# Cross attention's order of work in a hybrid decoder: last rows turned earlier, logarithm table loaded earlier, memory values in halves

### What does this kernel compute?

```python
def rms_norm(x, g):
    y = x * lax.rsqrt(jnp.mean(x * x, axis=-1, keepdims=True) + 1e-6)
    return y * g

def memory_cross_attention(h, m, w_cq, w_ckv, qn, kn, w_co):   # 4 heads of 64
    q = rms_norm((h @ w_cq).reshape(B, S, X_HEADS, X_DH), qn)
    kv = (m @ w_ckv).reshape(B, M, 2, X_HEADS, X_DH)
    k = rms_norm(kv[:, :, 0], kn)
    v = kv[:, :, 1]
    logits = jnp.einsum('bshd,bmhd->bhsm', q, k) * (X_DH ** -0.5)
    p = jax.nn.softmax(logits, axis=-1)
    o = jnp.einsum('bhsm,bmhd->bshd', p, v).reshape(B, S, X_HEADS * X_DH)
    return o @ w_co

for l in range(2):                                             # S = 512, D = 1024, M = 256
    x = x + token_mixer(rms_norm(x, norm_mix[l])) @ w_out[l]
    x = x + memory_cross_attention(rms_norm(x, norm_x[l]), rms_norm(mem, norm_mem[l]), ...)
    x = x + hierarchical_moe(rms_norm(x, norm_ffn[l]), ...)    # 16 experts, two per token
```

### Which lines change?

Four edits to the order of the work. The last tile's rows are turned after the first half of the memory keys instead of after both halves. A logarithm of a constant is computed ahead of the first squares, so that its table is loaded there. The memory values go to bank 7, their first half is made before the logits and their second half after the first two tiles' logits; they are copied after the second tile's exponentials. The second tile's logits have banks 2 and 3 of their own, and the third tile's logits come before the first tile's values.

```diff
--- before.py
+++ after.py
@@ -1460,6 +1460,11 @@
                 return A[KINDS[q][0]][l:l + 1, 0:1].rearrange("o e (c p) n -> p (o e c) n", p=P)
 
             X_SUMS = [0, 1, 6]
+            V_BANK = 7
+
+            def CL_BANK(t):
+
+                return 2 if t == 1 else 4
             R_BANK = [4, 5, 6, 0]
 
             def GROUP(h):
@@ -1558,8 +1563,9 @@
                     for c in range(KD):
                         last = nc.tensor.matmul(ps[4][:, M * i:M * i + M], wckv[:, c, P * i:P * i + P], memT[:, c, :],
                                                 start=(c == 0), stop=(c == KD - 1))
+                    if i == 0:
+                        rows_turned(XM + NT - 1, 6)
                 last.then_inc(sN["cp_done"], 1)
-                rows_turned(XM + NT - 1, 6)
 
                 def head_sums(n):
                     pe.wait_ge(sN["sq_ready"], NORMS + n + 1)
@@ -1581,20 +1587,21 @@
                             last.then_inc(sN["cp_done"], 1)
                 head_sums(0)
                 head_sums(1)
-                for i in range(2):
+                def memory_values(i):
                     for c in range(KD):
-                        last = nc.tensor.matmul(ps[5][:, 256 * i:256 * i + 256], memT[:, c, P * i:P * i + P],
+                        last = nc.tensor.matmul(ps[V_BANK][:, 256 * i:256 * i + 256], memT[:, c, P * i:P * i + P],
                                                 wckv[:, c, 256:512], start=(c == 0), stop=(c == KD - 1))
                         if i == 0 and c == 1:
                             head_sums(2)
-                last.then_inc(sN["cp_done"], 1)
+                    if i:
+                        last.then_inc(sN["cp_done"], 1)
 
                 def logits(t):
-                    if t:
-                        pe.wait_ge(sN["c_exp"], t)
+                    if t >= 2:
+                        pe.wait_ge(sN["c_exp"], 2 * t - 3)
                     for h in range(XH):
                         r = pair_rows(h, XD)
-                        last = nc.tensor.matmul(ps[4 + h % 2][:, M * (h // 2):M * (h // 2) + M], cqT[r, h // 2, P * t:P * t + P],
+                        last = nc.tensor.matmul(ps[CL_BANK(t) + h % 2][:, M * (h // 2):M * (h // 2) + M], cqT[r, h // 2, P * t:P * t + P],
                                                 ckT[r, h // 2, :], start=True, stop=True)
                     last.then_inc(sN["cl_done"], 1)
 
@@ -1646,13 +1653,15 @@
                             last = nc.tensor.matmul(o, hT[:, c, P * t:P * t + P], wr[:, c, :], start=(c == 0), stop=(c == KD - 1))
                     last.then_inc(sN["r_done"], 1)
 
+                memory_values(0)
                 pe.wait_ge(sN["cn_done"], 3)
-                pe.wait_ge(sN["cp_out"], 1)
                 logits(0)
                 logits(1)
+                memory_values(1)
+                pe.wait_ge(sN["cp_out"], 1)
                 turn(0)
+                logits(2)
                 values(0)
-                logits(2)
                 turn(1)
                 co_project(0)
                 values(1)
@@ -1758,6 +1767,7 @@
                         act.wait_ge(sN["sum_done"], NORMS + n - 1)
                     do(nc.scalar.activation(sq[:, n % 2, :], src, ACT.Square), "sq_ready", wait=False)
 
+                nc.scalar.activation(small[:, 63:64], ones[:, 0:1], ACT.Ln)
                 for n in range(3):
                     head_squares(n, ps[(4, 2, 3)[n]])
                 for n in range(3):
@@ -1767,15 +1777,16 @@
                 for n in range(3):
                     act.wait_ge(ca_, lns - 2 + n)
                     do(nc.scalar.activation(wide[n], wide[n], ACT.Exp, scale=-0.5), "sums_root", wait=False)
-                act.wait_ge(sN["cp_done"], 4)
-                do(nc.scalar.activation(cv, ps[5].rearrange("p (i n) -> p i n", i=2), ACT.Copy), "cp_out", wait=False)
+                def memory_values():
+                    act.wait_ge(sN["cp_done"], 4)
+                    do(nc.scalar.activation(cv, ps[V_BANK].rearrange("p (i n) -> p i n", i=2), ACT.Copy), "cp_out", wait=False)
 
                 def exps(t):
                     act.wait_ge(sN["c_nm"], t + 1)
                     if t >= 2:
                         act.wait_ge(sN["c_pt"], t - 1)
                     for g in range(XH):
-                        last = nc.scalar.activation(clg[t % 2][:, g, :], ps[4 + g // 2][:, M * (g % 2):M * (g % 2) + M], ACT.Exp,
+                        last = nc.scalar.activation(clg[t % 2][:, g, :], ps[CL_BANK(t) + g // 2][:, M * (g % 2):M * (g % 2) + M], ACT.Exp,
                                                     bias=small[:, 20 + 4 * (t % 2) + g:21 + 4 * (t % 2) + g], scale=XD ** -0.5,
                                                     accum_out=small[:, 28 + 4 * (t % 2) + g:29 + 4 * (t % 2) + g])
                     last.then_inc(sN["c_exp"], 1)
@@ -1802,11 +1813,12 @@
                     nc.scalar.activation(wh[0][:, part(0, j), :], raw[0][:, part(0, j), :], ACT.Copy).then_inc(s_head[0], 1)
 
                 exps(0)
+                exps(1)
+                memory_values()
                 turned(0)
-                exps(1)
+                exps(2)
                 tile_output(0)
                 turned(1)
-                exps(2)
                 tile_output(1)
                 row_squares(0)
                 turned(2)
@@ -1883,7 +1895,8 @@
                 def row_max(t):
                     dve.wait_ge(sN["cl_done"], t + 1)
                     m = small[:, 20 + 4 * (t % 2):24 + 4 * (t % 2)]
-                    do(V.reduce_max(m, psw[:, 4 * 512:6 * 512].rearrange("p (h m) -> p h m", m=M), AX))
+                    at = 512 * CL_BANK(t)
+                    do(V.reduce_max(m, psw[:, at:at + 1024].rearrange("p (h m) -> p h m", m=M), AX))
                     do(V.tensor_scalar(m, m, -XD ** -0.5, None, ALU.mult), "c_nm")
 
                 def normalise(t):
@@ -1903,10 +1916,10 @@
                                        gains("gffn", 4 * q, 4), ALU.mult), "f_hT")
 
                 row_max(0)
+                row_max(1)
                 normalise(0)
-                row_max(1)
+                row_max(2)
                 normalise(1)
-                row_max(2)
                 add(0)
                 normalise(2)
                 row_max(3)
```

### Where does the old version spend its time?

How to read it: one execution, slowest core, us unless ns; L and a number is a source line. 1 busy time by engine, 2 the same in 40 slices (tenths; PEclk the granted TensorE clock), 3 DMA queues, 4 the chain that set the end, 5 groups by cost and what they waited for, 6 DMA issues and landing times.

```text
span 1510.7 us, 20256 instructions
## 1 busy us (share of the span) xinstructions
PE 1425.4 (94%) x6710; PEld 1037.1 (69%) x6710; DVE 1155.0 (76%) x1658; ACT 908.5 (60%) x1346; POOL 549.6 (36%) x240
## 2 busy tenths in 40 slices
PE   7999999998899999999799999999989899999996
PEld 4787465567577887777556864654766778887773
DVE  5797897333579999999758968963425899999996
ACT  5743355743557878788475533458235588778881
POOL 2432332060005655554542414311400166655544
PEclk9999999999989999999999999999999899999998
DMA  7342610413149999999651421105040599999994
GB/s 230 92 99 55 221 48 9 168 29 113 55 141 337 400 399 399 399 399 399 222 195 43 112 88 65 57 1 197 1 167 1 187 373 399 398 398 398 398 401 187
DMA packets 151483, 312.72 MB, mean 207 GB/s; under 512 B 33158, under 2 KB 46380, under 8 KB 151228
## 3 DMA queue, kind: packets, MB, share of 16 engines
q1 hardware_dynamic: 140300, 271.39, 49.7%
q0 software_dynamic: 6624, 24.12, 4.2%
q10 hardware_dynamic: 4496, 16.40, 2.7%
HBM read 287.76 MB, written 29.50 MB: 210 GB/s over the span
## 4 chain that ended last, share of the span: by engine, by line
PE 48%; DVE 23%; DMA 16%; issue 6%; ACT 6%; DVEq 1%; POOL 0%; SPq 0%; ACTq 0%; POOLq 0%
PE ps L709 13%; DMA arena<-in_w_down 10%; PE ps L727 7%; DVE rest_w_down L1434 7%; PE ps L1511 5%; DMA arena<-in_w_gate 4%; DVE rest_w_up L1434 3%; DVE rest_w_gate L1434 3%; PE ps L1533 3%; DVE xg_rest L1447 2%; PE ps L816 2%; PE ps L1627 2%; PE ps L730 2%; ACT head_w_down L1429 2%; PE ps L1646 1%
## 5 line engine op out<-in xcount | busy, mean ns | idle before, releaser
L2097 POOL TENSOR_TENSOR rest_w_down<-arena,head_w_down 128x2048 fp32r<-128x2048 f32 x30 | 188.9, 6296 | 194.5 <-ACT head_w_down L1429 194.5
L1434 DVE TENSOR_TENSOR rest_w_down<-arena,head_w_down 128x2048 fp32r<-128x2048 f32 x30 | 150.0, 5002 | 15.2 <-ACT head_w_down L1429 15.2
L1434 DVE TENSOR_TENSOR rest_w_gate<-arena,head_w_gate 128x2048 fp32r<-128x2048 f32 x64 | 145.8, 2279 | 0.1
L1434 DVE TENSOR_TENSOR rest_w_up<-arena,head_w_up 128x2048 fp32r<-128x2048 f32 x64 | 143.4, 2280 | 0.1
L1429 ACT ACTIVATE head_w_gate<-arena 128x2048 fp32r<-128x2048 f32 x60 | 114.8, 1919 | 41.4 <-DMA arena<-in_w_gate 41.4
L1429 ACT ACTIVATE head_w_down<-arena 128x2048 fp32r<-128x2048 f32 x60 | 115.2, 1926 | 37.8 <-DMA arena<-in_w_down 37.3
L1429 ACT ACTIVATE head_w_up<-arena 128x2048 fp32r<-128x2048 f32 x64 | 122.0, 1945 | 8.6 <-DMA arena<-in_w_up 8.6
L727 PE MATMUL ps<-hT,arena 128*128 128x512 f32 x224 | 107.7, 620 | 3.3 <-ACT arena L949 3.2
L1418 PE MATMUL ps<-head_w_gate,xg_head 128*128 128x512 f32 x256 | 104.3, 408 | 4.5 <-DVE xg_rest L1447 3.6
L1408 PE MATMUL ps<-head_w_down,he_head 128*128 128x512 f32 x240 | 99.6, 415 | 6.9 <-DVE rest_w_down L1434 4.4
L1420 PE MATMUL ps<-head_w_gate,xg_rest 128*128 128x512 f32 x256 | 100.2, 391 | 0.0
(11 more groups left out here) (380 smaller groups left out, 3514.2 us busy)
## 6 DMA issues: line engine op xcount, KB each, us to landing
arena<-in_w_gate SPq DMA_DIRECT2D x64, 1024.0 KB, 10.4
arena<-in_w_up SPq DMA_DIRECT2D x64, 1024.0 KB, 11.3
arena<-in_w_down SPq DMA_DIRECT2D x64, 1024.0 KB, 10.5
arena<-in_w_in SPq DMA_DIRECT2D x10, 1536.0 KB, 6.8
yrows<-yb ACTq DMA_DIRECT2D x30, 512.0 KB, 6.3
arena<-in_w_in SPq DMA_DIRECT2D x4, 2048.0 KB, 8.6
x<-in_x SPq DMA_DIRECT2D x8, 512.0 KB, 13.6
arena<-in_w_in SPq DMA_DIRECT2D x16, 256.0 KB, 4.7
```

Source lines behind the costliest of these rows:

```text
L1434: nc.vector.tensor_tensor(wl[q][:, c, :], raw[q][:, c, :], wh[q][:, c, :].bitcast(F32), ALU.subtract).then_inc(s_split[q], 1)
L2097: nc.gpsimd.tensor_tensor(wl[2][:, c, :], raw[2][:, c, :], wh[2][:, c, :].bitcast(F32), ALU.subtract)\
```

### How fast was the old version?

| | |
|---|---|
| time, median of 3 runs | 1521.34 us (1517.69 to 1522.93) |
| profiled execution: its own time, its span | 1513.06 us, 1510.7 us |
| TensorE matmul busy | 1425.4 us, 94% of the span |
| VectorE busy | 1155.0 us, 76% |
| ScalarE busy | 908.5 us, 60% |
| mean granted TensorE clock | 0.974 |
| chain that ended last: PE, DVE, DMA | 48%, 23%, 16% |

### Did it help?

The kernel now needs 0.79% less time.

The kernel after took 1508.96 us (median of 5 runs, 1503.71 to 1510.49) against 1519.08 us before (5 runs): ratio 0.9921, 95% interval 0.9898 to 0.9943. That is 10 us less where 5.6 were forecast.

What follows compares the result with a forecast made beforehand. No engine is full: a chain of short steps from output projection to expert router sets the time, once per layer. Saving 2 x (1.0 + 1.8) = 5.6 us from 1521.3 gives about 1516 us, range 1511.5 to 1520.5.

Steps and rivals of the forecast that it cites:

- The move of the rows: Before the query products: VectorE's 0.99 us wait for the last tile's transposes goes, TensorE's work unchanged; 1.0 us per layer.
- The logarithm's table: At the third logarithm: the table load took 1.28 us, but that logarithm waits for sums; about 0.5 us comes back.
- Cross attention's order: After normalised queries: logits start 1.6 us earlier, second turn near 385.9 against 387.71; 1.8 us per layer including table's gain.
- The way to slower: Ahead of cross attention's logits: TensorE idles, its clock may halve, losing about 3 us net per layer, 1528 us.
- The sum: Over both layers: 2 x (1.0 + 1.8) = 5.6 us saved, 1521.3 to 1515.7, about 1516 us.

### Why was the prediction too small?

The direction was right and the size was half: 1508.96 us against 1519.08, 10 us less, where 5.6 were forecast. The main cause of the measured gain, worth half of it or a little more, is the earlier turning of the last tile's rows, and most of its worth is TensorE's clock: with that move alone the kernel took 1512.35 us against 1519.85, and its traced layers lost 2.7 and 2.5 us up to the first expert product, where 1.0 had been forecast. The other half is cross attention's order and the table: with the move alone taken back the kernel took 1514.41 us against 1519.85.

- **The move of the rows: the step that failed.** The prediction said "TensorE does the same work. I count 1.0 us per layer." The 1.0 us was right: the query products start 1.08 us earlier. The work is the same too, but its place is not, and the prediction put the clock of the query products behind it at nothing. Before, TensorE idled 1.90 us between the turned rows and the query products, the granted clock fell to the lower level within 1 us of their beginning and stood at 0.50 from 353.0 to 356.0 us, and the whole stretch had 0.86 of full speed: 12.6 us. With half of the keys' products in that gap it stayed at 1.00: 11.0 us. Two products of ones put into the gap, with nothing moved, gave the same 10.97 us in both layers, so the idle time is the cause and not the order; that kernel took 1516.4 us against 1519.85. In all eight traced layers with the gap these products took 12.6 us, in all six without it 11.0. The Trainium skill (TensorE: Matmul & The Clock Gate, What's actually happening) says that the throttled state is the default and activity releases it; the trace agrees here, with 1.00 where work was added and 0.86 where it was not.
- **The logarithm's table.** "Only about 0.5 us comes back" held: 9.17 us from the sums to the normalised queries became 8.62. The load took 1.28 us in both kernels, but the third logarithm had to wait for its sums anyway. The Trainium skill (ScalarE: Activation LUTs, What ACT_TABLE_LOAD costs) has about 1283 ns for the load; the trace agrees with 1.28 us.
- **Cross attention's order: the second step that failed.** The prediction had the logits start as soon as the queries are normalised, the first turn wait for the values' copy, and the second turn come 1.8 us earlier, 0.5 of them from the table; "Behind it the tiles follow as before." Up to the second turn this held: counted from the normalised queries it came 1.64 us earlier in the first layer (13.94 us before, 12.30 after) and 1.32 in the second (14.56 and 13.24), where 1.3 had been forecast. Behind it the tiles did not follow as before. In the first layer the stretch at the lower clock only moved: before, it lay in the second tile's logits and the first turn, and after, in the second turn (1.96 us in place of 1.09) and the output projection behind it (4.25 in place of 3.43). At the end of cross attention 0.42 and 0.43 us were left. Another 1.96 and 1.26 us came in the routing, where nothing was forecast: the first layer's last 32 router products took 5.19 us in place of 6.85, and VectorE's wait of 1.76 us for them vanished. With this order alone the kernel took 1513.61 us against 1519.24 and its routing 8.98 and 8.84 us, against 10.91 and 10.10 before.
- **That the routing is a matter of the clock** was shown by the old order with two products of ones, read by nobody, among the router's: 8.84 and 8.85 us. As a whole that kernel was not shown to be faster (1519.93 us against 1519.24). Why the new order leaves the clock up longer there was not shown. The stretch from the inverse roots had 0.62 and 0.61 of full speed after, and 0.50 in both layers before.
- **The way to slower.** The prediction feared that TensorE would idle ahead of the logits, that its clock would then halve, and that this would lose about 3 us net per layer (with 1521.3 us that makes 1527, not its 1528). It was real but smaller: with cross attention's order alone the first layer's logits ran at 0.50, 16 products in 3.79 us, and the first turn came 1.76 us later than before, but at the end of cross attention only 0.10 us were lost, and with the routing the layer still gained 2.05. It also came in the second layer of the kernel after, where the logits took 3.55 us and the first turn stood 8.01 us behind the normalised queries, against 7.06 in the first layer.
- **The sum.** Forecast: 1.0 + 1.8, 2.8 us per layer. Measured: 5.81 and 4.85 up to the first expert product, 9.8 over the whole trace and 10.1 by the medians. Over both layers the forecast lacked 3.2 us of clock in the query products and 3.2 us in the routing, and had 1.75 us too many in cross attention. That what is saved ahead passes on to the end held for this pair of traces but for about 1 us.

### What carries over to other kernels?

Before moving work, look at the idle time that TensorE has just ahead of its next dense stretch and at the granted clock in it: products moved into such a gap can give back more than the wait they shorten, here 1.6 us of clock beside 1.1 us of wait. A cheap test of that is to fill the gap with products that nobody reads and move nothing. Where steps on TensorE are short, list the stretches of lower clock before and after, since a saving in one place can be eaten, or doubled, by where the next one falls.

### What did the hardware show that was not expected?

An idle time of 1.90 us was enough to cost 1.6 us in the products behind it, and 0.17 us in its place cost nothing. TensorE's clock was also low where the engine was busy throughout: in the first layer's routing before, PE was busy 10.91 of 10.91 us at 0.50, at first in the router's products of 20 columns each, and then in six products of ones of 512 columns that the kernel had there already. With two products of 512 columns among the router's the clock of the stretch was 0.81 and the products took 1.86 us for 16, so that adding work ended the routing earlier. Which property of the router's products keeps the clock down was not tested.
